# A diffusion backbone layer on eight cores: the rounded copy of a slot's x made by ScalarE instead of VectorE

**Profiler page.** One profiled execution on the slowest core, in us unless ns is written; L12 is line 12 of the kernel. 1 busy time (PEld: TensorE's weight loads), 2 busy tenths in 40 slices (PEclk: granted clock), 3 DMA queues, 4 the chain that ended last, 5 costly groups with the idle time before them and its releaser, 6 DMA issues.

```text
span 701.7 us, 8254 instructions; the slowest of 8 cores (693.3 to 701.7 us)
## 1 busy us (share of the span) xinstructions
PE 601.2 (86%) x2998; PEld 512.3 (73%) x2998; DVE 607.2 (87%) x942; ACT 314.7 (45%) x517; POOL 385.1 (55%) x212
## 2 busy tenths in 40 slices
PE   7889796567877886769995999999999999999970
PEld 3159795536877775769574849999999989899950
DVE  1559999999999999996999696888888888888877
ACT  2242535044796955656831263434343434343430
POOL 0027876904496794903443156466656565656543
PEclk9999899769898997868886888999999999999995
DMA  8977634004052346116481354344444444444311
GB/s 261 332 232 225 224 152 121 1 0 122 3 178 92 106 135 180 32 60 222 133 275 57 106 180 150 120 126 143 126 137 133 136 133 133 137 127 142 107 76 60
DMA packets 23625, 95.04 MB, mean 135 GB/s; under 512 B 2720, under 2 KB 2848, under 8 KB 21280
## 3 DMA queue, kind: packets, MB, share of 16 engines
q1 hardware_dynamic: 22576, 90.83, 40.4%
q10 hardware_dynamic: 1008, 3.67, 1.8%
HBM read 93.44 MB, written 1.05 MB: 135 GB/s over the span
## 4 chain that ended last, share of the span: by engine, by line
DVE 61%; PE 21%; issue 7%; DMA 5%; ACT 5%; SPq 1%; DVEq 0%; ACTq 0%
DVE work L1366 23%; DVE work L1051 12%; PE ps L509 9%; DVE work L1348 7%; PE ps L634 5%; DMA work<-x_win 5%; PE ps L582 3%; DVE work L1064 3%; PE ps L597 3%; DVE work L1129 2%; ACT work L920 2%; DVE x L1019 2%; DVE work L1086 2%; DVE work L1107 2%; DVE x L1352 1%
## 5 line engine op out<-in xcount | busy, mean ns | idle before, releaser
L1408 POOL TENSOR_TENSOR ring<-work,ring 128x1024 fp32r<-128x1024 f32 x82 | 205.3, 2514 | 186.0 <-ACT ring L709 186.0
L509 PE MATMUL ps<-x,ring 128*128 128x384 f32 (+1 forms) x1344 | 252.4, 347 | 11.4 <-POOL ring L1408 6.8
L509 PEld LDWEIGHTS ps<-x,ring 128*128 128x128 f32 x1344 | 244.6, 195 | 17.9 <-POOL ring L1408 10.2
L1366 DVE SCALAR_TENSOR_TENSOR work<-ps,work 128x252 f32<-128x252 f32 (+1 forms) x352 | 167.2, 480 | 32.7 <-ACT work L920 22.5
L509 PE MATMUL ps<-x,keep 128*128 128x260 f32 (+2 forms) x864 | 120.1, 302 | 12.4 <-DVE work L1064 12.4
L509 PEld LDWEIGHTS ps<-x,keep 128*128 128x128 f32 x864 | 117.5, 202 | 14.5 <-issue 13.8
L1051 DVE SCALAR_TENSOR_TENSOR work<-work,pars 128x384 f32<-128x384 f32 x100 | 95.7, 1007 | 0.8
L709 ACT ACTIVATE ring<-work 128x1024 fp32r<-128x1024 f32 x82 | 83.9, 1047 | 15.4 <-DMA work<-w_mix 14.2
L1428 POOL TENSOR_SCALAR work<-work,mod 128x260 f32<-128x260 f32 x64 | 71.4, 1128 | 21.5 <-DMA work<-x_slot 21.5
L582 PE MATMUL ps<-work 128*128 128x256 f32 (+2 forms) x176 | 50.7, 450 | 32.4 <-DVE work L1064 19.1
L677 PE MATMUL ps<-ring,x 128*128 128x512 f32 x264 | 67.0, 403 | 6.5 <-POOL ring L1408 5.9
(11 more groups left out here) (140 smaller groups left out, 618.2 us busy)
## 6 DMA issues: line engine op xcount, KB each, us to landing
work<-w_up SPq DMA_DIRECT2D x44, 512.0 KB, 3.9
work<-w_ada SPq DMA_DIRECT2D x32, 512.0 KB, 5.3
work<-w_mix SPq DMA_DIRECT2D x24, 512.0 KB, 5.5
work<-w_down SPq DMA_DIRECT2D x22, 512.0 KB, 3.6
work<-x_slot SPq DMA_DIRECT2D x8, 1040.0 KB, 6.5
work<-w_ada SPq DMA_DIRECT2D x8, 1024.0 KB, 18.8
work<-gate ACTq DMA_DIRECT2D x7, 512.0 KB, 4.1
work<-rows SPq DMA_DIRECT2D x2, 1024.0 KB, 6.5
```

The source lines that it names most:

```text
L509: mm = pe.matmul(dst, w[:, a, k * P:(k + 1) * P], x[:, b, k, lo:lo + n], start=k == 0 and i == 0, stop=k == KT - 1 and i == 2)
L1366: v.scalar_tensor_tensor(out=part, in0=z_of(p, s)[:, dr:dr + OWN // GRID_W, at:at + w], scalar=tap_w[:, p, s, k:k + 1], in1=part, op0=ALU. ...
L1408: g.tensor_tensor(hi[:, 1], land[LAND_OF[i]], hi[:, 0].bitcast(F32), ALU.subtract).then_inc(w_lo, 1)
```

**Old kernel.**

| what | value |
|---|---|
| time before, median of 3 runs | 702.44 us (700.34 to 705.1) |
| the profiled execution's own time | 703.61 us |
| its span on the slowest core (core 5) | 701.7 us |
| spans of the eight cores | 693.3 to 701.7 us |
| VectorE (DVE) busy over the span | 607.2 us, 87% |
| TensorE (PE) busy over the span | 601.2 us, 86% |
| GpSimd (POOL) busy over the span | 385.1 us, 55% |
| ScalarE (ACT) busy over the span | 314.7 us, 45% |
| VectorE share of the chain that ended last | 61% |

**Reference program.**

```python
def _rglru(xc, wa, ba, wx, bx, lam, h0, reverse):
    r = sigmoid(_block_diag(xf, wa, ba))
    i = sigmoid(_block_diag(xf, wx, bx))
    log_a = -RG_C * r * softplus(-lam)
    a = exp(log_a)
    u = sqrt(-expm1(2.0 * log_a)) * (i * xf)
    return _linear_scan(a, u, h0, reverse)
...
h = x * (1 + scale) + shift                     # adaLN
rx = h @ w_in[:, COL_RG_X:COL_RG_GATE]
xr = _dwconv1d(rx, rg_conv_w, rg_conv_b, 2, 1)  # 4 taps
h_f, h_b = _rglru(xr, ...), _rglru(xr, ..., reverse=True)
m = concat(conv_group, (h_f + h_b) * gelu(rg)) @ w_out
x = layer_norm(alpha * x + g1 * m)
x = layer_norm(alpha * x + g2 * conv_ffn(modulate(x)))
```

**Change tried.** For blocks 5 to 8 the rounded copy of x, which sets `x_split[q][:, 0]`, is made by ScalarE. VectorE still makes it for blocks 1 to 4, and makes the difference `x_split[q][:, 1]` for all. On ScalarE the copy of block q + 1 stands in turn q, behind `decay_exp(u)` and the last first tap of block q, and ahead of `root(u)`. VectorE's split of block q + 1 stands where it stood, at the end of its turn q - 1. The semaphore waits of the copy are the same as before.

```diff
@@ scalar
+            def x_high(q):
+                a.wait_ge(h_ready, READY[q])
+                a.wait_ge(rx_mm, GT * (q - 1))
+                a.activation(x_split[q][:, 0], x_raw[q], ACT.Copy).then_inc(h_hi, 1)
+
...
                 decay_exp(u)
                 if q < NB - 1:
                     first_tap(q, [3])
+                if q + 1 < NB:
+                    x_high(q + 1)
                 root(u)
@@ vector
             def x_parts(q):
-                v.wait_ge(h_ready, READY[q])
-                if q <= SLOT0:
-                    v.wait_ge(rg_mm, GT)
-                else:
-                    v.wait_ge(rx_mm, GT * (q - 1))
-                v.tensor_copy(x_split[q][:, 0], x_raw[q]).then_inc(h_hi, 1)
+                if q <= SLOT0 + 2:
+                    v.wait_ge(h_ready, READY[q])
+                    if q <= SLOT0:
+                        v.wait_ge(rg_mm, GT)
+                    else:
+                        v.wait_ge(rx_mm, GT * (q - 1))
+                    v.tensor_copy(x_split[q][:, 0], x_raw[q]).then_inc(h_hi, 1)
                 v.wait_ge(h_hi, q)
                 v.tensor_tensor(x_split[q][:, 1], x_raw[q], x_split[q][:, 0].bitcast(F32), ALU.subtract)\
                  .then_inc(h_lo, 1)
```

**Forecast.** VectorE was taken to bound the kernel here: some 48 us of waits less 6.5 us of copies, or 42, less about 6 and 8 to 12 us coming back, left about 25 us, so 727 us, range 714 to 741 us.

**Effect.** Change in run time: +5.6%.

| what | before | after |
|---|---|---|
| median time | 702.22 us (4 runs, 700.34 to 705.1) | 741.78 us (4 runs, 739.14 to 743.11) |
| ratio to before, 95% interval | | 1.0555 [1.0508, 1.0602] |
| spans of the cores | 693.3 to 701.7 us | 734.2 to 737.3 us |
| VectorE busy | 607.2 us, 87% | 595.9 us, 81% |
| ScalarE busy | 314.7 us, 45% | 322.1 us, 44% |

The kernel became 5.6% slower, by about 40 us. In some executions the cores of one die show a lower granted clock and take longer, and the ratios go by the other runs alone. Its columns are the line, the instruction and its count, then busy time with the mean ns of one, then idle time ahead of it and what ended that.

A forecast was written before the change was run, and what follows sets the result against it.

The forecast's parts named there:

- VectorE bounds this stage: Where the change acts, VectorE has almost no idle time from 225 to 327 us, and its queue leads to the mixer's end.
- the strongest rival: Rival in the behind-the-split wait experiment: TensorE starved of late split x, VectorE's idle only a symptom; 702 to 706 us.
- The length of each wait: At the splits of blocks 5 to 8, VectorE waits for ScalarE's copy: 12, about 10, about 12, 12 to 15 us.
- The wait is paid anew in each turn: A VectorE delay delays ScalarE's copy too, so the loss is paid again in every turn, some 48 us.
- The gross sum of 42 us: Over the four splits: waits of some 48 us, less 6.5 us for the copies taken off VectorE.
- What comes back: Shorter idle time behind the splits, about 6 us, and fewer GpSimd overlaps, 8 to 12 us, leave about 25 us.
- The idle time behind the splits: TensorE runs ahead while VectorE waits, so the 4.07 us idle stretch and its like shrink by about 6 us.
- The overlaps with GpSimd: GpSimd's work, which stretched VectorE's products and scans, falls partly into VectorE's waits; 8 to 12 us off the loss.
- Little came back after that: After this stage: no later stage has slack to take up the remaining loss of about 25 us.

**Why the kernel became slower, and why the prediction's direction was right and its size too small.**

**The main cause.** VectorE runs its queue in order, and its subtract for block q + 1 stands at the end of its turn q - 1. ScalarE's copy, which the subtract needs, stands near the end of ScalarE's turn q. So at every split VectorE stood idle until ScalarE had gone through gate outputs, tanh, exponentials and first taps of the next turn: 11.97, 9.72, 12.45 and 14.93 us, 49.07 us in all, against 6.5 us of copies taken off it. With only that wait put into the old kernel, and all copies still on VectorE, it took 740.97 us against 703.27 us; the changed kernel took 741.78 us. With the copy of three blocks on ScalarE but one turn earlier, it took 701.52 us.

**VectorE bounds this stage: right.** Its queue was full from 225 to 327 us of the old trace. Waits of 25.15 us put behind the split, where they keep no x from TensorE, made the kernel 26.3 us longer, in one run. This also speaks against the strongest rival, that TensorE starved of late x: with the waits ahead of the split, where x is late, the loss was no larger for each us of wait (37.7 us for 43.66 us). The 48.0 us that TensorE stood ahead of its projections followed from VectorE's waits.

**The length of each wait: right, and in one case without a reason.** The forecast took the distance between VectorE's place and ScalarE's place in the old trace, plus 2.1 us for the copy, and said 12, about 10, about 12 and 12 to 15 us. Measured were 11.97, 9.72, 12.45 and 14.93 us, and 1.93 to 1.97 us for a copy. For the third, block 7, the same reading gives 14.8 us (the tap ended at 288.5 us, VectorE's place was 275.8 us); the forecast does not say why it took 12.

**The wait is paid anew in each turn: right.** ScalarE's gate outputs wait for VectorE's scans, or for TensorE's gates, which wait for VectorE's taps, so ScalarE cannot catch up while VectorE stands. With block 5 alone moved the kernel lost 10 to 11 us, and the later splits had no wait. The gross sum of 42 us was therefore right too: 49.07 - 6.47 = 42.6 us.

**What comes back: wrong, and this is the step that failed.** The forecast took 14 to 18 us off the 42 us, for two reasons, and got about 25 us where about 40 us were measured. Of the 42.6 us, 2 to 3 us are missing from the measured loss. Inside the stage, with what each core had lost or gained before the first split taken out, 0.7 to 1.6 us came back on six cores and 3.3 and 4.9 us on cores 4 and 5. The two terms are best read on one core, here core 7 in both traces.

*The idle time behind the splits* was to shrink by about 6 us, as TensorE would run ahead. Before, on core 7, it was 1.76 + 2.20 = 3.96 us (the first row is VectorE's last ahead of its first split in the stage):

```profile
231.91 0.23 DVE L1119 TENSOR_SCALAR from_at<-state,pars 128x4 f32<-128x4 f32 x1
...
327.65 0.42 DVE L1064 SCALAR_TENSOR_TENSOR work<-ps,pars,work 128x192 f32<-128x192 f32 x1 [1.76 <-ACT work L733]
330.27 1.72 DVE L1064 SCALAR_TENSOR_TENSOR work<-ps,pars,work 128x192 f32<-128x192 f32 x5 [2.20 <-ACT work L733]
```

After, it was 4.66 + 2.20 = 6.86 us, longer by 2.9 us. TensorE did run ahead with the first two groups of block 8, but the last two stand behind the gates of block 7, and the gates wait for VectorE's taps. TensorE's timeline on core 7, the gates and the last two groups, first before (with an earlier call of the gates) and then after:

```profile
303.43 6.35 PE L582 MATMUL ps<-work 128*128 128x256 f32 x16 [9.80 <-issue]
...
320.71 3.64 PE L582 MATMUL ps<-work 128*128 128x256 f32 x16
324.00 5.69 PE L509 MATMUL ps<-x,keep 128*128 128x196 f32 x48
```

```profile
361.00 6.11 PE L582 MATMUL ps<-work 128*128 128x256 f32 x16 [5.07 <-issue]
366.76 5.69 PE L509 MATMUL ps<-x,keep 128*128 128x196 f32 x48
```

The gates took 6.11 us for 3.64. TensorE had been busy without a break and at full granted clock (1.00, which is 2.4 GHz) from 312 to 332 us before; after, it came out of an idle stretch of 5.07 us, and the mean grant from 361 to 367 us was 0.59, most of that stretch at the lower of the two levels, 1.2 GHz. The old kernel shows the same where its gates came out of an idle stretch of 9.80 us: they took 6.35 us. The forecast had also read its 6.8 us of idle time on core 5, whose grant from 312 to 332 us was 0.81; six of the eight cores had about 3.96 us. On core 5 itself the idle time shrank only from 6.79 to 6.14 us.

*The overlaps with GpSimd* were to cost 8 to 12 us less. The windows view gives the busy time of VectorE in this stage on core 7, before and after (us, then each engine's busy time and count, then the granted clock):

```profile
234.00:332.00 98.00, 76.27 (x495) 68.34 (x494) 92.99 (x129) 65.15 (x117) 58.98 (x41) 0.91 0.38 124
```

```profile
234.00:375.00 141.00, 86.56 (x505) 78.32 (x504) 85.00 (x126) 74.23 (x124) 48.31 (x41) 0.77 0.29 86
```

VectorE's busy time (the third pair) fell by 8.0 us, of which 5.2 us are the three copies inside the window. The windows do not begin and end at quite the same instructions. Read from VectorE's last row ahead of the first split (231.91 us before, 232.92 us after) to block 8's last taps (330.27 and 373.03 us), its busy time fell by 10.2 us. The four copies are 6.47 us of that, so the overlaps gave back 3.75 us; on the eight cores it was 2.8 to 4.2 us. GpSimd's modulation did move into VectorE's waits, but that mostly sped GpSimd up: the eight for block 6 took 4.32 us for 8.53. Its other work (input factors, the low part of a weight, the convolution's norm) is released by ScalarE's and VectorE's progress, so it meets VectorE's work again after every wait. A pair of 4-column instructions shows it in VectorE's timeline after the change, with GpSimd's rows of the same time behind it:

```profile
315.86 4.62 DVE L1111 SCALAR_TENSOR_TENSOR start_at<-state,pars,start_at 128x4 f32<-128x4 f32 x2
```

```profile
315.75 2.36 POOL L1449 TENSOR_TENSOR work<-work 128x1024 f32<-128x1024 f32 x1
318.07 2.39 POOL L1416 TENSOR_TENSOR ring<-work,ring 128x1024 fp32r<-128x1024 f32 x1
```

The pair took 4.62 us where such a pair took 0.48 us in the turns next to it, and it ended within 0.1 us of the two GpSimd instructions. The Trainium skill, "SBUF — State Buffer", section "🔬 SBUF: two separate sides", says that VectorE and GpSimd share one pair of ports, held as an exclusive lock for a whole instruction by whichever starts first, so that the other is blocked and not slowed in proportion. The traces agree in kind: here the loss comes in steps of about one GpSimd instruction, not as an even slowdown. That port itself was not isolated by a run here.

The sum on core 7 is then: 49.07 us of waits, less 6.47 us of copies, plus 2.9 us of longer idle time, less 3.75 us of overlap, is 41.75 us. The overlap is not measured by itself: it is what the busy time fell by beyond the copies. With the 1.0 us by which core 7 came later to the first split, block 8's last taps started 42.8 us later. Little came back after that, as the forecast said: 40.3 us at those taps in the median of the cores, and 39.6 us at the end.

**What stays open.** With the copies one turn earlier, 5.2 us left VectorE's queue and 1.8 us were gained. The trace shows where some of it went, a longer subtract (3.83 us for 2.56 us) and TensorE as the next limit at block 8, but no run took these apart.

**What to carry to other kernels.**

When an instruction moves to a less busy engine, compare the two places in time: where the consumer stands in its own queue, and when the producer's engine reaches the new place. ScalarE was 45% busy and the copy cost it 1.97 us, yet the wait was 10 to 15 us each time, because the copy stood one turn too late, and it repeats wherever the producer's queue depends in turn on the waiting engine. The Trainium skill, "Perfetto Trace Analysis", section "Optimizing Scalar/DVE Operations", says that with VectorE saturated it may make sense to give some of its work to ScalarE; here it gained 0.2% with three copies a turn earlier (0.9979 of the time), and with the copies late the time was 1.0555 of before.

Credit for what a delay gives back should be small unless a row shows it: work that is released by the delayed engine moves along with it and meets it again. Read idle times on more than one core before summing them, as they can differ with the clock: 6.79 us on core 5 at a grant of 0.81, and 3.96 us on core 7 at 1.00 (both from 312 to 332 us of the old trace).

**What the runs showed of the hardware.**

With the waits, the granted clock of TensorE in this stage was lower as well: its mean fell from 0.91 (core 7, 234 to 332 us, busy 78% of that time) to 0.77 (234 to 375 us, busy 61%). A group of 16 gate products took 3.64 us where TensorE had been busy without a break, and 6.11 and 6.35 us behind idle stretches of 5.07 and 9.80 us. Idle time is not the whole of it: on core 5 of the old trace the grant from 312 to 332 us was 0.81 with TensorE busy throughout, and the same group took 4.41 us there.

ScalarE copied 128x2080 elements in 1.93 to 1.97 us. VectorE took 1.23 to 1.25 us for three of its four copies before the change, and 2.75 us for the one that began at 275.81 us, 0.7 us after this tensor_tensor of GpSimd had begun (core 5):

```profile
275.12 2.34 POOL L1408 TENSOR_TENSOR ring<-work,ring 128x1024 fp32r<-128x1024 f32 x1 [5.37 <-ACT ring L709]
```

That instruction ended at 277.46 us and the copy 1.1 us later, so the copy lost about the time for which the other still ran. GpSimd being busy does not by itself stretch the copy: the one at 257.42 us lay inside a run of its modulations (252.03 to 263.21 us) and took 1.25 us.
